# A two-layer decoder trunk on one core: the second feed-forward's loads wait for the scan, and the first residual quarter is updated ahead of the weight splits

**Profiler page.** One profiled execution on the slowest core, in us unless ns is written; L12 is line 12 of the kernel. 1 busy time (PEld: TensorE's weight loads), 2 busy tenths in 40 slices (PEclk: granted clock), 3 DMA queues, 4 the chain that ended last, 5 costly groups with the idle time before them and its releaser, 6 DMA issues.

```text
span 1084.2 us, 19172 instructions
## 1 busy us (share of the span) xinstructions
PE 1058.5 (98%) x8333; PEld 963.3 (89%) x8333; DVE 792.6 (73%) x1031; ACT 555.0 (51%) x681; POOL 49.4 (5%) x32
## 2 busy tenths in 40 slices
PE   7999999999888999999999999999999999999998
PEld 7999988998777799998889999888788889999976
DVE  5877788799852586777968677897765547667795
ACT  6644454685672364444645444455565436444361
POOL 1000000110172000000000000001000000000000
PEclk9999999999998899999999999999999999999999
DMA  9855536453005266652657565356555475666351
GB/s 313 269 185 193 194 117 221 126 195 117 2 4 158 77 199 191 192 189 88 233 185 243 179 193 176 125 209 227 179 174 191 155 233 159 192 194 195 117 181 52
DMA packets 127197, 184.90 MB, mean 171 GB/s; under 512 B 4205, under 2 KB 101722, under 8 KB 126986
## 3 DMA queue, kind: packets, MB, share of 16 engines
q1 hardware_dynamic: 126368, 181.85, 51.1%
q0 software_dynamic: 448, 1.71, 0.5%
q10 hardware_dynamic: 298, 0.12, 0.1%
HBM read 182.62 MB, written 1.05 MB: 169 GB/s over the span
## 4 chain that ended last, share of the span: by engine, by line
PE 89%; DVE 5%; issue 2%; ACT 2%; DMA 0%; POOLq 0%; ACTq 0%; POOL 0%; DVEq 0%
PE banks L1484 24%; PE banks L1486 24%; PE banks L1485 24%; PE banks L1562 2%; PE banks L1566 2%; PE banks L1563 2%; PE banks L1919 2%; PE banks L1645 1%; PE banks L1646 1%; PE banks L1647 1%; DVE arena L1010 1%; PE banks L1609 1%; ACT whi L487 1%; PE banks L2142 1%; DVE wlo L933 1%
## 5 line engine op out<-in xcount | busy, mean ns | idle before, releaser
L487 ACT ACTIVATE whi<-raw 128x2048 fp32r<-128x2048 f32 (+2 forms) x171 | 314.5, 1854 | 207.0 <-PE banks L1486 181.2
L933 DVE TENSOR_TENSOR wlo<-raw,whi 128x2048 fp32r<-128x2048 f32 (+2 forms) x147 | 336.5, 2297 | 111.0 <-ACT whi L487 110.8
L1484 PE MATMUL banks<-xTh,whi 128*128 128x256 f32 x1408 | 397.1, 282 | 1.3 <-DVE wlo L1149 1.1
L1485 PE MATMUL banks<-xTl,whi 128*128 128x256 f32 x1408 | 396.2, 281 | 0.0
L1486 PE MATMUL banks<-xTh,wlo 128*128 128x256 f32 x1408 | 396.1, 281 | 0.0
L1484 PEld LDWEIGHTS banks<-xTh,whi 128*128 128x128 f32 x1408 | 265.9, 189 | 2.1 <-issue 1.7
L1485 PEld LDWEIGHTS banks<-xTl,whi 128*128 128x128 f32 x1408 | 266.0, 189 | 0.0
L1486 PEld LDWEIGHTS banks<-xTh,wlo 128*128 128x128 f32 x1408 | 266.0, 189 | 0.0
L1484 PE MATMUL banks<-whi,hTh 128*128 128x512 f32 (+1 forms) x180 | 74.6, 415 | 1.1 <-DVE wlo L1020 1.1
L1486 PE MATMUL banks<-whi,hTl 128*128 128x512 f32 (+1 forms) x180 | 71.6, 398 | 0.0
L1485 PE MATMUL banks<-wlo,hTh 128*128 128x512 f32 (+1 forms) x180 | 71.4, 397 | 0.0
(11 more groups left out here) (280 smaller groups left out, 1465.1 us busy)
## 6 DMA issues: line engine op xcount, KB each, us to landing
raw<-in_ffn_w_up SPq DMA_DIRECT2D x44, 1024.0 KB, 5.4
raw<-in_ffn_w_down SPq DMA_DIRECT2D x44, 1024.0 KB, 4.9
raw<-in_ffn_w_gate SPq DMA_DIRECT2D x43, 1024.0 KB, 5.4
raw<-in_sg_w_in SPq DMA_DIRECT2D x16, 1024.0 KB, 6.8
raw<-in_ab_w_in SPq DMA_DIRECT2D x8, 1024.0 KB, 5.3
raw<-in_sg_w_out SPq DMA_DIRECT2D x8, 1024.0 KB, 5.1
raw<-in_ab_w_out SPq DMA_DIRECT2D x4, 1024.0 KB, 4.9
raw<-in_ab_w_in SPq DMA_DIRECT2D x2, 832.0 KB, 5.6
```

The costliest lines, as they stand in the source:

```text
L487: A(whi[:, j % SLOTS, 0:n], raw[:, j % SLOTS, 0:n], ACT.Copy).then_inc(S("hi_ready"), 1)
L933: TT(wlo[:, j % SLOTS, 0:n], raw[:, j % SLOTS, 0:n], whi[:, j % SLOTS, 0:n].bitcast(f32), ALU.subtract).then_inc(S("lo_ready"), 1)
L1484: mm(out_ap, lh, rh, start=first, stop=False)
L1485: mm(out_ap, lh, rl, start=False, stop=False)
```

**Starting point.**

- median of 3 runs: 1083.76 us (1080.38 to 1086.53)
- profiled execution, time: 1086.0 us
- profiled execution, span: 1084.2 us
- TensorE clock granted over the span: 0.992 of full
- ScalarE busy: 555.0 us, 51%
- GpSimd busy: 49.4 us, 5%
- read from HBM: 182.62 MB, 169 GB/s over the span
- loads: queue of 126368 packets, 181.85 MB, 51.1% of 16 engines
- instruction queues: 66 packets, 1.08 MB, and 17 packets, 0.14 MB

**Task.**

```
def swiglu(h, w_gate, w_up, w_down):
    return (jax.nn.silu(h @ w_gate) * (h @ w_up)) @ w_down
...
    for l in range(DEPTH):
        x = x + 0.5 * swiglu(rms_norm(x, norm_w[l, 0]), ffn_w_gate[l, 0], ffn_w_up[l, 0], ffn_w_down[l, 0])
        h = rms_norm(x, norm_w[l, 1])
        if l % 2 == 0:
            x = x + mixer_mla_gdn(h, ...)
        else:
            x = x + mixer_spatial_gating(h, ...)
        x = x + 0.5 * swiglu(rms_norm(x, norm_w[l, 2]), ffn_w_gate[l, 1], ffn_w_up[l, 1], ffn_w_down[l, 1])
```

```
    def step(state, xs):
        u_i, w_i, a_i, qd_i, kt_i, gl_i = xs
        v_new = u_i - jnp.einsum('bhcd,bhde->bhce', w_i, state)
        o_i = jnp.einsum('bhcd,bhde->bhce', qd_i, state) + jnp.einsum('bhcj,bhje->bhce', a_i, v_new)
        state = state * jnp.exp(gl_i)[..., None] + jnp.einsum('bhcd,bhce->bhde', kt_i, v_new)
        return state, o_i
```

**Patch.** Two edits. SyncE waits for the fourth count of `v_sums` (the state products of the last scan step) ahead of the second feed-forward's loads, where it waited for the first count of `w_sums` (the products ahead of the scan). And VectorE, behind the first mixer, no longer splits units b + 16 and b + 17 ahead of `next_x` but hands b + 16 to it, so that the splits stand behind the first and the fourth residual update.

```diff
             if stop_after not in ("ffn0", "ab"):
-                sp_.wait_ge(S("w_sums"), 1)
+                sp_.wait_ge(S("v_sums"), 4)
                 ffn_loads(u_ffn[1])
                 ffn_loads(u_ffn[2])
...
             yT_lo(4, 8)
-            for j in range(16, 18):
-                lo(b + j)
-            next_x(2, [1.0, 1.0])
+            next_x(2, [1.0, 1.0], b + 16)
             if stop_after == "ab":
                 return
```

**Predicted.** PE was taken to bound nearly all the span, losing time only where idle or slow. Gains of 7.97 us (loads) and 1.83 (DVE order) made 9.80, so 1083.76 became 1074.0 us, range 1070.5 to 1080.5.

**Outcome.** The kernel now needs 0.68% less time.

| | before | after |
|---|---|---|
| median of 7 runs | 1082.2 us (1080.12 to 1086.53) | 1076.56 us (1076.04 to 1077.45) |
| profiled execution, time | 1086.0 us | 1076.37 us |
| profiled execution, span | 1084.2 us | 1074.6 us |
| granted clock over the span | 0.992 | 0.998 |

The ratio of the runs is 0.9932, with a 95% interval of 0.9904 to 0.9961: faster, by 3.9 to 9.6 per thousand. On another chip it came out as 0.9929 (0.9904 to 0.9954). The forecast was 1074.0 with 1070.5 to 1080.5. For the profiled execution it was 1076.2, and that came within 0.2 us; for the median it was 2.6 us too low. Most striking is a thing that no forecast named: the runs of before spread over 6.4 us, those of after over 1.4.

A forecast was written before the change was run, and what follows sets the result against it.

The forecast's parts named there:

- 1, the gap: PE's idle stretch ahead of the third scan step, read as missing instructions stuck behind weight loads, goes: 2.64 us.
- 2, third step to first 512-column matmul: The scan's third and fourth steps run at full clock instead of half: 7.88 us becomes 4.85, gain 3.03 us.
- 3, on to the transposes: First half of the output projection at full clock, until PE waits for DVE: 8.25 us becomes 5.95, gain 2.30 us.
- part two: DVE's new order behind the first mixer: first residual update ahead of the weight splits, ending PE's idle time, gain 1.83 us.
- the landing: First two later-issued weight units land at 350.8 and about 354, covered by 3.7 and 2.4 us: cost 0.
- the late split: Split of b+17 moved behind the fourth residual update, with PE's matmul on it following the transposes: cost 0, bound 0.1 us.
- the load of b + 21: SP's load needing b+17's slot, issued at 369.7, landing by 376, wanted at 381.1: covered by 5 us.
- the instruction blocks beside the loads: Blocks meeting the loads behind the scan, where each lasts some five times as long: cost 0, other end 2.6 us.
- Rival A: Clock falls all the same between 344 and 358 though the gap closes: 1079.3 us, chance 0.14.
- Rival B: Gap is not the loads' doing and stays, only DVE's new order counts: 1081.9 us, chance 0.11.
- Rival C: Late weights: b+16 lands behind 362.4 and delays PE's first matmul on it; 1089 us or more, chance 0.03.
- The 6.9 us without an instruction packet: From 335 to 341.9 no instruction-queue packet beside 2245 weight packets, taken as sign that loads hold instruction blocks up.

The follow-up runs named there:

- part two alone: Changed kernel with the loads back ahead of the scan, only VectorE's new order kept: 1079.14 us, ratio to before 0.9989 (0.9962 to 1.0015), in two groups.
- the loads from the scan's start: Changed kernel with the loads waiting for the first count of v_sums instead of the fourth: 1084.32 us.
- two loads: Changed kernel with two of the four 1 MB loads issued ahead of the scan, the rest behind it: 1079.01 us, in two groups.
- the dose: Changed kernel with one or two of the four loads issued ahead of the scan, the rest behind it: 1076.61 us with one, 1079.01 us with two.
- the count of instructions: VectorE's new order, loads ahead of the scan, AT products done twice, to see where PE stops: 1085.73 us in a single run.
- part one alone: Changed kernel with VectorE's old order back, only the loads behind the scan kept: 1080.03 us, ratio to before 0.9971 (0.9951 to 0.9991).
- a kernel with 2.24 us in its profile: Changed kernel with 12 short linked VectorE operations ahead of the second state, so PE idles with no load in flight: 1083.21 us (1081.82 to 1086.4).

**Why the prediction was right, and where it wasn't.**

Against the profiled execution, each term, from distances in the earlier trace rows and in the timeline after:

| term | forecast | measured |
|---|---|---|
| 1, the gap: first L2102 to third L2090, 6.56 before, 342.31 - 338.54 = 3.77 after | 2.64 | 2.79 |
| 2, third step to first 512-column matmul: 7.88 before, 347.22 - 342.31 = 4.91 after | 3.03 | 2.97 |
| 3, on to the transposes: 8.25 before, 353.16 - 347.22 = 5.94 after | 2.30 | 2.31 |
| part two, on to the quarter's transposes: 8.83 before, 360.06 - 353.16 = 6.90 after | 1.83 | 1.93 |
| sum | 9.80 | 10.00 |

(The first L2102 of before is at 338.08.) The scan began 0.46 us later after than before, which leaves 9.5 of the spans' 9.6. What I costed at 0 was 0: the landing, the late split, the load of b + 21 (issued at 370.07, forecast 369.7), and the instruction blocks beside the loads, since PE has no "issue" wait from 347 on. The landing had less cover than I gave it: b + 16 was wanted at 354.93 (forecast 354.5), and b + 17, issued at 346.00, took 9.2 us and landed at 355.2 (forecast 354), 1.6 us ahead of its rounding at 356.8, where I had 2.4.

**The step that failed is the last of the sum**, "1083.76 - 9.80 = 1074.0 for the median". It took the profiled execution of before for a usual one that lies 2.2 us high by an offset, and carried its whole loss over to the median. But the executions of before are not one kind: many gather at 1079 with a clock of 0.998 and many at 1087 with 0.992, some 8 us apart, which is what the gap and the clock behind it are worth (2.79 + 2.97 + 2.31 us in the table). The changed kernel plus part two's 1.9 us is 1078.5, which is where the upper-clock runs of before begin (1077.9). So the quicker executions seem to have no gap at all. For it speaks also part two alone, whose quicker group (1076.1 to 1077.6) has just the changed kernel's time, and the loads from the scan's start, with two runs at 1075.67 and 1076.92. This is argued from times and not shown: each of the six traces in which the four loads go out together, just ahead of the scan or at its start, has the gap. The gain is then some 2.5 us against the executions at 1079, 5 against those between and 10 against those at 1087, and the difference of the medians, 5.6, depends on how many there are of each. The three runs known beforehand, spread over 6 us against a clock loss that I had myself put at 5.3, could have told me.

Rival A (the clock falls all the same, 0.14) did not come: no run of the changed kernel is under 0.996. In the traces without the gap the clock holds at 1.00 through the scan's thin work, and with the 1.07 us of two loads too. The stretch at the lower clock lasts 13.7 us in the profiled execution of before and 10.2 in both its further traces, so terms 2 and 3 are sized for the one trace that I had read. Rival B (the gap isn't the loads' doing, 0.11) is excluded by the dose and by the count of instructions. Rival C was far from deciding. In part two I gave the idle time its own length alone, and left out that it too can bring the lower clock.

On the two rules of the Trainium skill that spoke against term 1. "DMA: Bandwidth & Descriptors", section Queues, rings and completion order, would have an engine give a waiting instruction block its turn after a packet or so. The runs don't agree: from one block to the next it is 3.7 to 5.3 us here in the traces without loads in flight, but 7.0 with two loads and 8.2 in the kernel before. The 6.9 us without an instruction packet, on which the prediction went, say less than they seem to, as 5.2 us pass without one in the changed kernel too; about 3 us of delay are the loads' own. By "Runtime: NRT & Kernel Launch", section Instruction fetch mechanics, PE holds 2048 instructions, and one late block could not stop it. In the kernel before PE started 354 matmuls and weight loads between the last block's packet at 333.9 and its stop, and then stood still with the next block late, so the measurement decides against that as well.

**What to carry to other kernels.**

A bulk load can stop an engine that needs nothing of it: where TensorE issues small matmuls fast, its own instructions are traffic, and 2 MB in flight, in the inversion 1 MB, were enough to starve it. Put large loads beside long instructions, and look for "issue" waits with a full DMA window and no packet of the instruction queue in it. Here a stop of 2.2 us or more in front of thinly occupied TensorE work cost its length and then the clock, some three times the idle time in all; and when a kernel's runs spread more than its neighbours' do, compare their granted clocks before putting a profiled execution's loss against the median.

**What was not expected of the hardware.**

- PE stopped at the same number of its own instructions in kernels with different work there (3502 or 3503 matmuls and 3503 weight loads).
- PE does not resume at once when the late block comes, but 2.5 to 2.7 us after its packet starts, in all seven traces with the gap.
- An idle time of 1.83 or 1.84 us ahead of L1609 brought the lower clock in two of four traces, while 1.07 us in the scan did not; of a kernel with 2.24 us in its profile all 12 runs have clocks of 0.992 or 0.994.
- The same program has executions at 1079 and at 1087 us. Both edits together narrowed its runs from 6.4 to 1.4 us; part one alone left 4.6 (12 runs), beside 10.5 of the kernel before (35 runs).
